# A ring of 18 cells for the experts' weights, three experts to a loop turn, the first gather ahead of the branch

### What does this kernel compute?

```
logits = xt @ w_router + b_router
top_val, top_idx = lax.top_k(logits, 4)
gates = softmax(top_val)
for each expert e, on the tokens that chose it:
    hdn = xb @ w_up[e] + b_up[e]                 # 1024 -> 2048
    gate_h = minimum(hdn[:, :1024], 7); up_h = clip(hdn[:, 1024:], -7, 7)
    act = (up_h + 1) * gate_h * sigmoid(1.702 * gate_h)
    y   = act @ w_down[e] + b_down[e]            # 1024 -> 1024
    out[token] += y * gate
h = layer_norm_2(2**0.25 * h + out, ln2_g, ln2_b)
h = h + sigmoid(h @ w_ple_gate + b_ple_gate) * (p @ w_ple)
```

### Which lines change?

It touches only the expert part.

- **18 cells.** Six regions of `work`, each of the size of a slot, join the ring (`EXTRA`). `CELLS` gives the order in which pairs take them: 6/7, 8/9, 10/11, 0/1, 12/13, 2/3, 4/5, 14/15, 16/17. 12 to 17 are the new ones; the two halves of such a pair do not lie side by side, so the DMA writes two pieces of 8 KiB to a partition instead of one of 16 KiB. Ahead of each new pair stand waits for what used the region before: 12/13 for the last `w_out` piece, 14/15 for the norm's result and DVE's `rows`, 16/17 for the last `embedding` (`("ple", 1, 1)`).
- **Three experts to a turn.** 18 cells hold one and a half experts; the loop body holds three experts (`TURN`), it runs ten times, and the last two experts (`TAIL`) are written out behind it. The last one has no gather.
- **First gather and biases ahead of the branch**, on TensorE, with DVE's selection for expert 0 and ACT's copy.
- **Loads moved.** `b_down` goes to the place right before the expert loads and waits for DVE's `("y", "g", 3)`. The last norm's parameters go to ring slot 5, behind `w_ple_gate`.
- `gut` (the up result before its transposes) lies in `hT` now, other tables in `work` moved. `many` is rewritten alike; it doesn't run.
- `Fork.level` evens the count of `pe_full` before the last combine, and DVE waits for that combine after the branch instead of inside it.

```diff
+EXTRA = (1024, Y, XC, IG, V, R)
+CELLS = (6, 7, 8, 9, 10, 11, 0, 1, 12, 13, 2, 3, 4, 5, 14, 15, 16, 17)
+TURN = len(CELLS) // 6
+TURNS = (EXPERTS - 2) // TURN
+TAIL = (TURN, TURN + 1)
...
             def load_pair(name, second, src):
-                s = pos[0] % RING
+                n = pos[0] % len(CELLS)
                 pos[0] += 2
+                s, s2 = CELLS[n], CELLS[n + 1]
                 loaded[s].add(name)
-                for x, i in ((name, s), (second, s + 1)):
+                for x, i in ((name, s), (second, s2)):
                     used[i].add(x)
                     slot_of[x] = i
                     sp.wait_ge(used[i].sem, used[i].at(x))
                     plain(sp)
-                sp.dma_start(ring[:, s:s + 2, :].rearrange("p s n -> p (s n)"), src).then_inc(loaded[s].sem, 16)
+                if s < RING:
+                    sp.dma_start(ring[:, s:s + 2, :].rearrange("p s n -> p (s n)"), src).then_inc(loaded[s].sem, 16)
+                    return
+                if s == RING:
+                    slot_used(sp, "w2o3")
+                elif s == RING + 2:
+                    sp.wait_ge(h_ready.sem, h_ready.at(("h", ("A",))))
+                    sp.wait_ge(dve_done.sem, dve_done.at("rows"))
+                else:
+                    sp.wait_ge(pe_full.sem, pe_full.at(("ple", 1, 1)))
+                    sp.wait_ge(dve_done.sem, dve_done.at(("y", "g", 3)))
+                lo, step = EXTRA[s - RING], EXTRA[s2 - RING] - EXTRA[s - RING]
+                dst = w(lo, 2 * step, "p (s n) -> p s n", s=2)[:, :, 0:SLOT]
+                sp.dma_start(dst, src.rearrange("p (s n) -> p s n", s=2)).then_inc(loaded[s].sem, 16)
...
+            pos[0] = 0
+            sp.wait_ge(dve_done.sem, dve_done.at(("y", "g", 3)))
+            sp.dma_start(work[0:32, BDOWN:BDOWN + 1024], a["b_down_2"].rearrange("a e n -> (a e) n"))\
+                .then_inc(bias_in.add("bdown"), 16)
+            with counted(book, sp, "e", TURNS, loaded + used) as e:
+                for i in range(TURN):
+                    expert(i, e * TURN + i)
+            for i in TAIL:
+                expert(i, TURN * TURNS + i - TURN)
+            pos[0], size[0] = 0, RING
             load("bpg", a["b_ple_gate_2"], None, part=1)
...
+                def expert(ph):
+                    gate_up(ph)
+                    turned(ph, 0)
+                    if ph != TAIL[-1]:
+                        pe.wait_ge(sel_ready.sem, sel_ready.at((ph, "sel")))
+                        gather((ph, "xg"))
+                    turned(ph, 1)
+                    combine((ph, "back"))
+                    gates_turned(ph)
+                    down(ph)
...
+            pe.wait_ge(h_ready.sem, h_ready.at(("h", ("A",))))
+            pe.wait_ge(dve_done.sem, dve_done.at("rows"))
+            pe.wait_ge(sel_ready.sem, sel_ready.at("sel0"))
+            gather("xg0")
+            expert_biases()
             pe.wait_ge(dve_done.sem, dve_done.at("most"))
             lines = emptied + [pe_full]
             fork = Fork(book, pe, "experts", lines)
             n = pe.value_load(most[0:1, 0:1])
```

More of the change, by code:

```diff
@@ L152, in end, with level @@
             ln.n = self.start[i]
+    def level(self, branch, ln):
+        mark = (self.name, "level")
+        self.book.place[ln.key, mark + (branch,)] = (ln.n, ())
+        if self.book.old_place is not None:
+            most = max(self.book.old_place[ln.key, mark + (b,)][0] for b in ("few", "many"))
+            if most > ln.n:
+                self.eng.wait_ge(ln.sem, ln.n)
+                self.eng.sem_inc(ln.sem, most - ln.n)
+                ln.n = most
     def join(self, name=None):
@@ L564, in _ @@
                 load(f"pg{j}", rows(wpg, 2 * j), "p (k n) -> p k n", k=2)
+            s = pos[0] % RING
+            used[s].add("last norm")
+            slot_of["last norm"] = s
+            sp.wait_ge(used[s].sem, used[s].at("last norm"))
+            for i, x in enumerate(("ln2_g_2", "ln2_b_2")):
+                sp.dma_start(ring[:, s, i * D:i * D + D], a[x][0:1, :].to_broadcast([P, D]))\
+                    .then_inc(loaded[s].add("last norm" if i else "last norm scale"), 16)
             out = a["out"].rearrange("a (t p) n -> p (a t) n", p=P)
@@ new lines, in gate_up @@
+                def gate_up(ph):
+                    for x in range(2):
+                        open_bank(x, (ph, "gu", x))
+                    copied = (ph, "GT") if ph == TAIL[-1] else (ph, "xg")
+                    pe.wait_ge(emptied[2].sem, emptied[2].at(copied))
+                    for k in range(DT):
+                        name = weight(ph, "u", k)
+                        s = arrived(name) if k % 2 == 0 else slot_of[name]
+                        for x in range(2):
+                            for lo, c0 in ((0, 0), (CAP, D)):
+                                mm = pe.matmul(ps[lo:lo + CAP, x, :],
+                                               work[:, XG + k * CAP:XG + k * CAP + CAP],
+                                               cell(s)[:, c0 + 512 * x:c0 + 512 * x + 512],
+                                               start=(k == 0), stop=(k == DT - 1))
+                            if k == DT - 1 and x == 0:
+                                full(mm, (ph, "gu", 0))
+                        mm.then_inc(used[s].sem, 1)
@@ new lines, in expert @@
+                def expert(ph):
[8 more added lines that the diff above has]
+                    down(ph)
+                with counted(book, pe, "few", TURNS, emptied + [pe_full], "e"):
+                    for i in range(TURN):
+                        expert(i)
@@ L1275, in many @@
                         open_bank(b, "summed")
-                        mm = pe.matmul(ps[:, b, :], ident[:], work[:, MACC + 512 * (b - 4):MACC + 512 * (b - 4) + 512],
+                        mm = pe.matmul(ps[:, b, :], ident[:], hn[:, t, half * 512:half * 512 + 512],
                                        start=True, stop=True)
-                    full(mm, ("summed", t))
+                    full(mm, ("end many", t))
             def gate_biases(branch):
@@ L1771, in _ @@
+                with counted(book, act, "many", TURNS, [act_done], "e"):
+                    for i in range(TURN):
+                        expert(i)
+                for i in TAIL:
+                    expert(i)
             act.wait_ge(dve_done.sem, dve_done.at("most"))
@@ L2581 @@
     book = Book()
-    for _ in range(2):
+    for _ in range(3):
         nc = _bacc.Bacc("TRN2", target_bir_lowering=False, num_devices=1)
```

336 lines of the change are left out of this document (173 added, 163 removed).

### What does the profiler show before the change?

One profiled execution on the slowest core, in us unless ns is written; L12 is line 12 of the kernel. 1 busy time (PEld: TensorE's weight loads), 2 busy tenths in 40 slices (PEclk: granted clock), 3 DMA queues, 4 the chain that ended last, 5 costly groups with the idle time before them and its releaser, 6 DMA issues. The chain is left out here.

```text
span 2479.2 us, 36288 instructions
## 1 busy us (share of the span) xinstructions
PE 2427.5 (98%) x15029; PEld 1784.5 (72%) x15029; DVE 1105.4 (45%) x1441; ACT 829.0 (33%) x961; POOL 196.2 (8%) x94
## 2 busy tenths in 40 slices
PE   8999999999999999999999999999999999999998
PEld 8999988999999998899998964444444444444444
DVE  4557856644644776664476751121111111111114
ACT  4444344433444334443347422222112122121112
POOL 0002402200200240220020100000000000000000
PEclk9999999999999999999999999999999999999999
DMA  7664453555556445456546566999999999999993
GB/s 243 213 203 157 150 187 131 176 194 180 187 187 202 156 152 172 153 170 204 171 125 201 160 261 250 427 429 428 428 429 427 429 429 428 429 429 429 428 429 150
DMA packets 215594, 665.14 MB, mean 268 GB/s; under 512 B 9873, under 2 KB 164239, under 8 KB 190912
## 3 DMA queue, kind: packets, MB, share of 16 engines
q1 hardware_dynamic: 215488, 663.57, 70.3%
HBM read 662.50 MB, written 1.05 MB: 268 GB/s over the span
## 5 line engine op out<-in xcount | busy, mean ns | idle before, releaser
L609 PE MATMUL ps<-ring_halves 128*128 128x256 f32 x5984 | 754.4, 284 | 0.0
L609 PEld LDWEIGHTS ps<-ring_halves 128*128 128x128 f32 x5984 | 735.3, 192 | 3.5 <-issue 0.6
L1835 DVE TENSOR_TENSOR ring_halves<-ring,ring_halves 128x2048 fp32r<-128x2048 f32 x206 | 511.5, 2491 | 361.7 <-ACT ring_halves L1353 361.6
L1353 ACT CAST ring_halves<-ring 128x2048 fp32r<-128x2048 f32 x206 | 391.2, 1903 | 276.9 <-PE ps L609 141.6
L1192 PE MATMUL ps<-ring,work 128*64 128x512 f32 x2048 | 452.4, 596 | 22.0 <-DMA ring<-in_w_up_dram 22.0
L1341 ACT COPY work<-ps 128x512 f32<-128x512 f32 x190 | 109.6, 586 | 838.0 <-PE ps L1192 396.1
L1192 PEld LDWEIGHTS ps<-ring,work 128*64 128x64 f32 x2048 | 145.6, 137 | 324.2 <-issue 270.3
L2342 DVE TENSOR_SCALAR work<-work 128x128 f32<-128x128 f32 x64 | 19.3, 344 | 608.0 <-PE ps L1192 608.0
L620 PE MATMUL ps<-ring_halves,work_halves 128*128 128x512 f32 x1184 | 288.5, 391 | 0.0
L620 PEld LDWEIGHTS ps<-ring_halves,work_halves 128*128 128x128 f32 x1184 | 219.7, 188 | 44.4 <-issue 0.5
L1230 PE MATMUL ps<-ring,work 128*64 128x512 f32 x1024 | 226.8, 595 | 2.0
(11 more groups left out here) (258 smaller groups left out, 1718.4 us busy)
## 6 DMA issues: line engine op xcount, KB each, us to landing
ring<-in_w_up_dram SPq DMA_DIRECT2D x128, 2048.0 KB, 23.8
ring<-in_w_down_dram SPq DMA_DIRECT2D x64, 2048.0 KB, 19.4
ring<-in_w_in_dram SPq DMA_DIRECT2D x52, 1024.0 KB, 5.3
ring<-in_ffn_gate_dram SPq DMA_DIRECT2D x44, 1024.0 KB, 5.3
ring<-in_ffn_up_dram SPq DMA_DIRECT2D x44, 1024.0 KB, 5.3
ring<-in_ffn_down_dram SPq DMA_DIRECT2D x44, 1024.0 KB, 4.9
ring<-in_w_out_dram SPq DMA_DIRECT2D x12, 1024.0 KB, 4.9
ring<-in_ca_k_dram SPq DMA_DIRECT2D x8, 1024.0 KB, 5.1
```

Source lines behind the costliest of these rows:

```text
L609: mm = pe.matmul(ps[:, bank, pt * T:pt * T + T], wt[:, o:o + P], x[:, k, :], start=(k == 0 and n == 0), stop=(k == DT - 1 and n == 2))
L1353: nc.scalar.copy(high_of(name)[:], ring[:, s, :]).then_inc(hi_done.add(name), 1)
L1835: v.tensor_tensor(ring_halves[s][:], ring[:, s, :], high_of(name)[:].bitcast(F32), ALU.subtract)\
```

### How long did it take before?

| | |
|---|---|
| median of 3 runs | 2478.63 us (2477.27 to 2479.52) |
| profiled execution | 2480.97 us |
| its span, first to last instruction | 2479.2 us |
| mean granted TensorE clock | 0.996 |
| expert loop, from its first up matmul to its last down matmul | 1503.69 to 2433.66 us |

### What happened to the run time?

Faster: a run takes 0.51% less time than it did.

The changed kernel takes 2466.26 us (median of 5 runs, 2461.56 to 2466.7), the kernel before 2477.27 (5 runs, 2474.7 to 2479.52) on the same chip: a ratio of 0.9949, interval 0.9935 to 0.9963. So the gain is 11.0, 14.6 and 9.3 us: the direction and the range of the prediction hold, and its -15.1 is beyond the largest of the three.

The account below looks back on a forecast made before the run. The prediction took the expert weight stream as the bound. Its terms, -14.7 (cells) + 4.1 (split pieces) - 0.8 (earlier gather) - 3.7 (last gather) = -15.1 us, gave 2463.5 us against the median 2478.6, range 2453 to 2475.

Parts of the forecast that it names:

- What bounds: Expert part: the weight stream decides expert 31's fourth up pair, ahead of TensorE by 16 us.
- Six cells: Ahead of the expert loop: three more weight pairs arrive in idle DMA time, -14.7 us.
- pieces: Expert weight stream: three of nine pairs written in 8 KiB pieces cost 0.068 us each, +4.1 us.
- 420 to 425 GB/s: Sign in the expert part: the rate of q1 in stretches where the stream decides.
- Hoist: Ahead of the loop: gather, biases and loop come sooner with the gather ahead of the branch, -0.8 us.
- Clock: Ahead of the first slot release: TensorE's low-clock stretch stays, 0, with ends -5.1 and +5.1 us.
- the 1509.5 forecast: Sign at the stream's restart: after nine pairs, the next is issued at about 1509.5 us.
- Last expert: Expert 31: no gather ahead of its down matmuls, -3.7 us.
- Around the end: Behind the experts: later norm parameters and DVE no longer jumping ahead of the join give 0, at most 0.5 us.
- Three experts to a turn: Expert loop: ten jumps instead of 32 and a longer body, hidden by TensorE's lead, 0 us.
- the rival of the loop's jump: At the loop's end, nine jumps back each wait for code; 10% chance, 2489.7 us if a jump takes 9 us.
- Sum: Whole kernel: all terms together, -15.1 us, giving 2463.5 us against the median 2478.6.

Follow-up runs that it names:

- after: The changed kernel as first profiled, against the kernel before; 2466.26 us, ratio 0.9949.
- after_again: The changed kernel run again without edits, against the kernel before; 2461.29 us, ratio 0.9941.
- after_third: The changed kernel run a third time without edits, against the kernel before; 2466.22 us, ratio 0.9952.
- hoist_undone: The changed kernel with first gather, its selection, copy and biases back inside the branch; 2466.19 us, ratio 0.9961 to the kernel before.
- norm_late: The changed kernel with the last norm's two loads held back until behind TensorE's jump; 2463.04 us, ratio 0.9945 to the kernel before.
- best: The changed kernel with two of nine pairs split instead of three, and the last norm's loads held behind TensorE's jump; 2459.65 us, ratio 0.9933.
- ring12: The changed kernel without the six new cells: twelve cells, two experts to a turn; 2475.13 us, ratio 0.9989 to the kernel before.
- many_first: The changed kernel with the two branches swapped, the unused one first; 2462.64 us, ratio 0.9949 to the kernel before.

### Why was the prediction right, and where it was off?

- **What bounds.** Right. The stream decides at the end (14 late fourth pairs, 1.24 us in the last), and expert 31's fourth up pair came at 2400.80. TensorE without waits would have been ready for it at 2006.22 + 13 x 28.04 + 10.5 = 2381.2, with 28.04 us an expert from (2006.22 - 1669.76) / 12. The stream decides by 19.6 us; the prediction said 16.
- **Six cells, -14.7, and pieces, +4.1.** Right: -10.6 together, C shows -9.8 (after), -8.9 and -9.8. The nine pairs were there by about 1502, as said. (Its 420 to 425 GB/s was wrong by its own working: 0.068 on a third of the pairs is half a per cent of 428; the rows show 427.) The first late pair came in expert 18, not 20.
- **Hoist, -0.8.** Right, 0.7 between the router's last transposes and the gather.
- **Clock, 0 with ends at 5.1.** The low stretch at the loop shortened: granted 0.81 in 1490 to 1500 and 0.75 in the 6 us after, against the 0.74 and 0.58 of the earlier trace rows. That gave 1.7 us (0.7 in A, 1.0 in B) in this profile; in after_again the low stretch is missing, in after_third it costs 3.4 again, as it does with the gather back inside the branch (hoist_undone). So it varies between executions of one kernel, and nothing here ties it to the change. The first issue came 4.3 us before the 1509.5 forecast. What wasn't thought of is the start of the kernel, with 2 us between profiles of the same code, and the second low stretch behind the last expert, with 3.4 or 5.1 us.
- **Last expert, -3.7.** The size was right, -3.66 (3.65 us between up and down matmuls; 3.3 was said). Down weights were there in time.
- **Around the end, 0: the step that failed.** The prediction took the jump at 3.88 us and as hidden, and held the moved norm parameters to be harmless because they are used 40 us later. Their use is not what they touch: they lengthen the stream beside which the fetch comes late. It also left out that the last expert's 3.7 us bring TensorE to the jump earlier, while SP's queue is as long as ever. The jump became 6.0 us. TensorE's sequencer starts it 4.8 us before the bias matmuls end (2417.0 and 2417.89 + 3.92; in the kernel before it was 3.5, not the 4.3 of the loop that the prediction used, and DVE's norm hid the rest). That lead no longer covered it, and 1.3 us of the gain went. The 0.5 that was said to be had from DVE's jump exists (14.35 in E before, 13.78 in norm_late); in the changed kernel the long jump swallows it, so E shows +0.8 instead of -0.6.
- **Three experts to a turn, 0.** Right, and the rival of the loop's jump is dead. Jumps at the loop's end, of the kernel after, and all DMA queues from 1576 to 2378:

```profile
L125 PEldq COMPARE_BRANCH  x10: 76/208/232, 1581.5 to 2355.4; - x10
```

```profile
## 3 DMA queue, kind: packets, MB, share of 16 engines
q1 hardware_dynamic: 30468, 342.33, 100.9%
```

  From 1576 to 2378, over the nine passes of 876 TensorE instructions that follow the first, no instruction queue appears, and a jump takes 0.21 us. The Trainium skill ("Runtime: NRT & Kernel Launch", section "Instruction fetch mechanics") states both 128 KiB held and only two blocks held; the first agrees with this trace, the second doesn't. A slow jump existed all the same, but at the other end: the prediction looked for it in the loop, where the code stays, and not behind it.
- **Sum.** Predicted -15.1; -14.0, -13.9 and -13.9 between profiles with start and low clock taken out; -11.0, -14.6 and -9.3 between medians. The profile of before, taken as the base, lies 3.7 us above the median of its five runs here (2480.97 against 2477.27). The parts of the change add to -9.8 - 3.7 - 0.7 + 0.8 = -13.4; about half a microsecond of what the profiles show isn't assigned to a part. That the second batch's median came within 0.5 of the forecast is luck: its profile had no low stretch ahead of the loop, and the other two batches gave 4 and 6 us less.

### What carries over to other kernels?

Where a stream of weights sets the pace, storage ahead of it is worth one transfer time for each transfer that fits into an idle stretch, and split pieces are to be priced from the next smaller size in the trace. When work is taken out right before a jump to code that hasn't run, look at what is still in the DMA queue then: the fetch comes later beside it (by over 2 us here), and a sequencer's lead which hid the jump may no longer do so. Before a gain of 2 or 3 us is believed or doubted, compare stretches of the timeline, take out those which no edit touches, and work out what the low clock cost in each profile.

### What did the runs show of the hardware?

- A jump to code that must be fetched took 3.6 to 3.9 us where data streamed for 2 us or less after its start, and 6.0 to 6.3 us beside longer streams, in eleven of twelve profiles; best, with 2 us of data, has 4.64. It ended 2.5 to 2.9 us after the instruction queue's packet, and didn't grow further in ring12 and many_first, where the data went on.
- ACT's table loads depend on the loop's length. Groups of the page's costliest-groups view by operation (count, busy us, mean ns, idle before), kernel before, then after:

```profile
L1341 ACT ACT_TABLE_LOAD x33 | 42.3, 1283 | 1.3 <-PEq L2583 0.7
L1756 ACT ACT_TABLE_LOAD x32 | 41.1, 1283 | 0.6
```

```profile
L1417 ACT ACT_TABLE_LOAD x11 | 14.1, 1283 | 1.0 <-PEq L2691 0.7
L1834 ACT ACT_TABLE_LOAD x10 | 12.8, 1283 | 0.2
```

  Two loads to a turn, not two to an expert: 65 become 21, and ACT's busy time falls from 829.0 to 772.3 us. In ring12, with two experts to a turn, it is 31 loads and 785.4 us. TensorE's expert takes 28.04 instead of 28.13. With the stream in charge that brings nothing here.
- The 64 matmuls at the start took 14.05 (after) or 15.99 us (after_third) in executions of one program, at a granted clock that reads 1.00 in both, and the span up to the loop varied by 4.8 us. Behind the last expert the low clock cost 3.4 us in five of the twelve profiles and 5.1 in seven. Why was not tried and stays open.
